# Running the Fourier branch inside the RG-LRU scan loop, with a recorded weight order and a fifth weight slot

## The chip, the cores and the metric

One Trainium2 chip, all 8 cores. Every core runs the same program on its own data: two context sequences of 256 tokens and one latent sequence of 1024 tokens; the cores exchange nothing. The metric is the device time of the slowest core in microseconds (us).

## What is computed

Two layers (DEPTH = 2) of a hybrid trunk, first for the context tokens (pass P, 512 tokens per core), then for the latent tokens (pass S, 1024 tokens per core). What matters of one layer:

```python
h = rmsnorm(x, p["norm1_g"]) * (1 + sc1) + sh1
z = h @ p["w_in"]                                    # 1024 -> 9216
zx, zg, zf, zc, zs, zgate = jnp.split(z, SPLIT_POINTS, axis=-1)
xc = dwconv1d(zx, p["lru_conv_w"], p["lru_conv_b"], LRU_PAD)
h_f, s_f = rglru_direction(xc, ..., False)           # gates r, i: block-diagonal 128x128
h_b, s_b = rglru_direction(xc, ..., True)            # a = exp(..r..), h = a*h + sqrt(1-a*a)*i*xc
y_a = (gelu(zg) * (h_f + h_b)) @ p["lru_out"]
y_b = fft2(zf (4 groups of 128 channels), axes=(tokens, channels)).real @ p["fourier_out"]
y_c, y_d = conformer branch, short-conv branch
x = x + g1 * (sum_k sigmoid(zgate_k) * y_k) @ p["w_o"]
x = x + g2 * ConvFFN(rmsnorm(x))                     # 1024 -> 2*2816, 3x3 depthwise, -> 1024
```

## The kernel before

Activations lie channel-major in SBUF: 128 channels on the partitions, tokens along the free axis, in tiles `t` of 512 tokens (NT = 1 in pass P, 2 in pass S). The weights stream from HBM: `w_issue` loads them, about 1 MB a piece in bf16, into `ws` slots (NWS = 4) in the order of the list `wq`, always as far ahead as slots are free. The loads are issued on GpSimd's queue (POOL), in its program order; a load into a slot waits there until the matmuls that read the slot's previous weight are done.

There is no scheduler. `S.op` appends each operation to its engine's list in the order in which the Python code runs and adds the semaphore waits that its buffers need; each engine then executes its list in order. What an engine overlaps follows from that order alone. Buffers come from first-in-first-out pools: 8 PSUM banks `ps`, 18 scratch tiles `tmp`, 6 `pad`, 4 `dg` (diagonal matrices for convolutions), 2 `ut`.

A layer runs the stages norm1, geluzg, lru, fft, outA, outB, conf, ..., wo, norm2, ffnup, ffndown. The change concerns two of them:

- **lru** loops over 8 chunks `c` of 128 channels. For one chunk PE projects it (8 matmuls per token tile, `ps<-hT,ws`), ACT copies the result into `pad`, PE convolves (4 matmuls per tile, `ps<-pad,dg`), ACT makes `xc` out of it, PE multiplies it by the gates' blocks (4 matmuls per tile, `ps<-tmp,ws` or `ps<-R,ws`), ACT applies tanh, exp and tanh, POOL squares, and ACT takes the square roots (`tmp<-tmp,consts`), at the end of the chunk's ACT work. DVE then does the scans: for each direction and tile two elementwise operations and a scan, and for the second direction two more (L279, L289, L713). During this stage 14 tiles of the big buffer `R1` join the scratch pool (`lru_extra`), so `R` in a row is often a scratch tile.
- **fft** follows when all 8 chunks are recorded. PE projects 4 groups (weight `in4`), ACT copies them. Then, per group (and in pass S per half of the output tokens, 8 pieces in all), stage 1 multiplies by the 128-point cosine and sine (`ps<-cs128t,tmp`), DVE casts that from PSUM into `ut` (L774), and stage 2 multiplies by the token-axis DFT (`ps<-d256t,ut` in pass P, `ps<-ws,ut` with two streamed weights `dftc`, `dfts` in pass S). ACT copies the result to `act2`, which only outB reads.

In **ffndown** each half of the outputs needs three weights at once (`w_get` of `down`, list `dsl`): three slots are held, one is left.

Of the kernel before, what the change touches and what calls it, by code (L numbers as in the profile page):

```python
# [6 lines left out]
F32 = mybir.dt.float32  # L7
# [145 lines left out]
def build_nc():  # L153
# [31 lines left out]
    with ExitStack() as ctx:  # L185
# [13 lines left out]
        NWS = 4  # L199
# [3 lines left out]
        NPAD = 6  # L203
# [3 lines left out]
        UTs = [sb("ut%d" % i, [128, 8, 256], BF16) for i in range(2)]  # L207
# [20 lines left out]
        ut_pool = FifoPool([Slot(Buf("ut%d" % i), UTs[i], "ut%d" % i) for i in range(2)])  # L228
        ps_pool = FifoPool([Slot(Buf("ps%d" % i), psb[i], "ps%d" % i) for i in range(8)])
        _xr = [R1[:, 1024 * j:1024 * (j + 1)].bitcast(F32) for j in list(range(8)) + list(range(16, 22))]  # L230
# [10 lines left out]
        _xal = [b_mg[j] for j in range(8)] + [b_a2[j] for j in range(4)] + [b_ffx[j] for j in range(2)]  # L241
# [124 lines left out]
        def w_get(name):  # L366
            i = wstate["next_get"]
            assert wq[i][0] == name, (wq[i][0], name)
            if i not in wstate["loaded"]:
                w_issue()  # L370
            assert i in wstate["loaded"], "no free weight slot for " + name
            wstate["next_get"] += 1
            slot = wstate["loaded"].pop(i)
            w_issue()
            return slot

        def w_free(slot):
            ws_pool.free(slot)
            w_issue()
# [67 lines left out]
        for kind in ("P", "S"):  # L447
            for l in range(DEPTH):
                build_wq(l, kind)

# [27 lines left out]
        def run_pass(kind):  # L478
# [121 lines left out]
            def layer(l):  # L600
# [15 lines left out]
                for g in (2, 3):  # L616
# [8 lines left out]
                    w_free(slot)  # L625
                S.phase = kind + str(l) + ":lru"
                alias_import()
# [117 lines left out]
                zfs = []  # L745
                for g in range(4):
                    zf = tmp_pool.alloc()
                    zfb = zf.t[:, :].bitcast(BF16)
                    for t in range(NT):
                        ps = ps_pool.alloc()  # L750
                        zmm(ps, slot, g, t)
                        act(zfb[:, tsl(t)], ps.t[:, :], AF.Copy, R=[ps.b], W=[zf.b])
                        ps_pool.free(ps)
                    zfs.append(zf)
                w_free(slot)
                nlt = NTOK // 128

                def fft_stage1(g):
                    zf = zfs[g]
                    zfb = zf.t[:, :].bitcast(BF16)  # L760
                    ut = ut_pool.alloc()
                    for lp in range(nlt // 2):
                        ps = ps_pool.alloc()

                        def f(h, ps=ps, lp=lp, zfb=zfb):
                            ins = None
                            for q in range(2):
                                lt = 2 * lp + q
                                ins = h.matmul(ps.t[:, q * 256:(q + 1) * 256], lhsT=zfb[:, lt * 128:(lt + 1) * 128],
                                               rhs=cs128[:, :], start=True, stop=True)  # L770
                            return ins
                        S.pe_log.append((S.phase, 2))
                        S.op("pe", f, reads=[zf.b, b_cs], writes=[ps.b])
                        S.op("dve", lambda h, ps=ps, lp=lp, ut=ut: h.tensor_copy(  # L774
                            out=ut.t[:, 2 * lp:2 * lp + 2, :], in_=ps.t[:, :].rearrange("p (a b) -> p a b", a=2)),
                            reads=[ps.b], writes=[ut.b])
                        ps_pool.free(ps)
                    return ut

                if P:  # L780
                    for g in range(4):
                        ut = fft_stage1(g)
                        ps = ps_pool.alloc()
                        for sq in range(2):
                            pairs = []
                            for lt in range(2):
                                pairs.append((ut.t[:, 2 * sq + lt, 0:128], d256[:, lt, 0:256]))
                                pairs.append((ut.t[:, 2 * sq + lt, 128:256], d256[:, lt, 256:512]))
                            mm((ps, ps.t[:, sq * 256:(sq + 1) * 256]), pairs, R=[ut.b, b_d256])
                        act(act2[:, g, 0:512], ps.t[:, :], AF.Copy, R=[ps.b], W=[b_a2[g][0]])  # L790
                        ps_pool.free(ps)
                        ut_pool.free(ut)
                else:
                    for hh in range(2):
                        dc = w_get(tag + "dftc%d" % hh)
                        ds = w_get(tag + "dfts%d" % hh)
                        for g in range(4):
                            ut = fft_stage1(g)
                            ps = ps_pool.alloc()
# [328 lines left out]
```

How the kernel before makes its waits and increments, by code:

```python
                def body(h, e=e):  # L117
                    sem_e = self.esem[e]
                    for waits, fn, dsem in self.q[e]:
                        for (s, v) in waits:
                            h.wait_ge(s, v)
                        if dsem is not None:
                            for ins in fn(h):
                                ins.then_inc(dsem, 16)
                        else:
                            fn(h).then_inc(sem_e, 1)
                    for (s, v) in self.pending[e]:
                        h.wait_ge(s, v)
```

## Time and profile before

| | us |
|---|---|
| profiled execution, slowest core: time | 3624.53 |
| its span from the first to the last instruction | 3622.8 |
| the other cores' spans | 3603.4 to 3621.2 |
| two runs timed apart from it | 3898.75 and 4050.16, median 3974.46 |
| busy in the span: PE / DVE / ACT / POOL | 2791.4 / 1183.6 / 1120.6 / 1009.2 |

The trace is that of core 0 of one execution. In rows of the timeline the first number is the start in us, the second the busy time; then come engine, line, operation, output tile <- inputs, shapes and the number of instructions merged into the row; in brackets stands how long the engine was idle before and whom it waited for. PE is TensorE, DVE VectorE, ACT ScalarE.

### The profile page before, as it was taken

How to read it: one execution, taken by the hardware profiler on the slowest of the kernel's cores; microseconds unless marked ns; L12 is line 12 of the kernel's file. 1: busy time of each engine (PE TensorE's matmuls, PEld its weight loads, DVE VectorE, ACT ScalarE, POOL GpSimd, SP SyncE). 2: the span in 40 equal slices, each digit the busy share in tenths (PEclk: the TensorE clock that was granted, in tenths of full speed). 3: DMA queues.
4: the chain of work that ended last, by engine and by line, in shares of the span. 5: the costliest groups of instructions: out<-in, count | busy, mean ns of one | idle time of the engine just before them, and what ended most of it. 6: DMA issues, size and time to landing. Idle time of an engine off the chain costs nothing.

```text
span 3622.8 us, 36505 instructions; the slowest of 8 cores (3603.4 to 3622.8 us)
## 1 busy us (share of the span) xinstructions
PE 2791.4 (77%) x12048; PEld 1207.5 (33%) x12048; DVE 1183.6 (33%) x1598; ACT 1120.6 (31%) x1642; POOL 1009.2 (28%) x888
## 2 busy tenths in 40 slices
PE   5559878557879735569789799985459979699985
PEld 2223333213333311234334344432124434244442
DVE  1352422144242125733144311113762224511112
ACT  1551322164222137712132311105841132311112
POOL 2224257121427203301301344301310310244410
PEclk9669999867999968799999899997679989899997
DMA  9537599643686441145135222224025404322221
GB/s 167 79 47 105 83 123 147 86 56 59 89 120 89 74 104 20 28 65 84 22 55 71 27 36 36 32 35 56 12 38 82 68 14 65 51 35 36 36 35 53
DMA packets 268039, 227.99 MB, mean 63 GB/s; under 512 B 21200, under 2 KB 257232, under 8 KB 267728
## 3 DMA queue, kind: packets, MB, share of 16 engines
q0 software_dynamic: 262496, 212.16, 40.8%
q1 hardware_dynamic: 5360, 13.51, 1.0%
q8 instruction: 101, 1.65, 0.2%
q14 instruction: 82, 0.67, 0.1%
HBM read 431.46 MB, written 6.32 MB: 121 GB/s over the span
## 4 chain that ended last, share of the span: by engine, by line
PE 68%; DVE 10%; ACT 9%; issue 5%; DMA 5%; POOL 2%; SPq 0%; DVEq 0%; ACTq 0%; POOLq 0%
PE ps L297 67%; ACT tmp L275 3%; DVE tmp L279 3%; DMA ws<-w_mod 2%; ACT R L275 2%; DMA ws<-ffn_down 2%; ACT tmp L274 2%; DVE ut L774 2%; DVE tmp L544 1%; ACT L275 1%; DMA ws<-w_in 1%; DVE pad L996 1%; DVE tmp L289 1%; DVE R L713 1%; DVE tmp L713 1%
## 5 line engine op out<-in xcount | busy, mean ns | idle before, releaser
L297 PE MATMUL ps<-hT,ws 128*128 128x512 bf16 x5568 | 1298.3, 388 | 93.8 <-ACT hT L275 82.2
L297 PE MATMUL ps<-pad,dg 128*128 128x512 bf16 x2856 | 699.7, 400 | 244.5 <-ACT pad L274 183.3
L297 PEld LDWEIGHTS ps<-hT,ws 128*128 128x128 bf16 x5568 | 553.7, 100 | 792.7 <-issue 171.1
L297 PE MATMUL ps<-R,ws 128*128 128x512 bf16 x2480 | 592.8, 389 | 100.1 <-DMA ws<-ffn_down 68.2
L297 PEld LDWEIGHTS ps<-pad,dg 128*128 128x128 bf16 x2856 | 279.5, 100 | 641.7 <-issue 344.6
L297 PEld LDWEIGHTS ps<-R,ws 128*128 128x128 bf16 x2480 | 245.2, 100 | 418.0 <-issue 142.6
L275 ACT ACTIVATE tmp<-ps,dpl 128x512 f32<-128x512 f32 x316 | 212.0, 681 | 466.0 <-PE ps L297 465.7
L519 POOL TENSOR_TENSOR dg<-identb,ppt 128x384 bf16<-128x384 bf16 (+2 forms) x224 | 303.8, 1379 | 0.0
L306 POOL DMA_DIRECT2D ws<-w_in x72 | 63.7, 886 | 827.4 <-PE ps L297 824.8
L274 ACT ACTIVATE pad<-ps 128x512 bf16<-128x512 f32 x228 | 134.7, 597 | 397.2 <-PE ps L297 321.9
L275 ACT ACTIVATE tmp<-ps,ppt 128x512 f32<-128x512 f32 (+1 forms) x186 | 124.9, 686 | 383.0 <-PE ps L297 378.5
L297 PE MATMUL ps<-tmp,onesb 128*128 128x512 bf16 x168 | 61.5, 532 | 203.6 <-ACT tmp L274 203.4
L996 DVE CAST pad<-ps 128x512 bf16<-128x512 f32 x132 | 91.8, 695 | 378.7 <-PE ps L297 352.7
L306 POOL DMA_DIRECT2D ws<-ffn_up x88 | 79.2, 906 | 463.5 <-PE ps L297 463.4
L289 DVE SCALAR_TENSOR_TENSOR R<-ps,ppt,tmp 128x512 bf16<-128x512 f32 x132 | 99.1, 751 | 334.0 <-PE ps L297 316.5
L279 DVE TENSOR_TENSOR tmp<-tmp 128x512 f32<-128x512 f32 x108 | 88.2, 816 | 323.1 <-ACT tmp L274 232.8
L274 ACT ACTIVATE tmp<-xT 128x512 bf16<-128x512 f32 x120 | 70.8, 623 | 380.5 <-DVE xT L289 353.8
L289 DVE SCALAR_TENSOR_TENSOR tmp<-tmp,ps 128x512 f32<-128x512 f32 x144 | 99.0, 688 | 181.5 <-PE ps L297 96.3
L275 ACT ACT_TABLE_LOAD x93 | 119.3, 1283 | 115.8 <-PE ps L297 73.8
L275 ACT ACTIVATE R<-ps,ppt 128x512 f32<-128x512 f32 (+1 forms) x90 | 59.5, 685 | 269.8 <-PE ps L297 258.6
L279 DVE TENSOR_TENSOR R<-R,tmp 128x512 bf16<-128x512 bf16 (+1 forms) x182 | 132.5, 728 | 20.1 <-DVE tmp L289 1.4
L519 POOL TENSOR_TENSOR dg<-identb,dpl 128x1152 bf16<-128x1152 bf16 x64 | 117.1, 1854 | 33.0 <-PE ps L297 32.9
(98 smaller groups left out, 1934.3 us busy)
## 6 DMA issues: line engine op xcount, KB each, us to landing
ws<-w_in POOLq DMA_DIRECT2D x72, 1024.0 KB, 11.5
ws<-ffn_up POOLq DMA_DIRECT2D x88, 512.0 KB, 7.7
ws<-w_mod POOLq DMA_DIRECT2D x24, 1024.0 KB, 16.1
ws<-ffn_down POOLq DMA_DIRECT2D x16, 1024.0 KB, 9.1
ws<-lru_out POOLq DMA_DIRECT2D x8, 1024.0 KB, 8.3
ws<-w_o POOLq DMA_DIRECT2D x8, 1024.0 KB, 8.5
ws<-ffn_down POOLq DMA_DIRECT2D x8, 768.0 KB, 12.0
ws<-fourier_out POOLq DMA_DIRECT2D x4, 1024.0 KB, 8.9
```

Source lines behind the costliest of these rows:

```text
L274: return h.activation(out=out, in_=in_, func=func, scale=scale)
L275: return h.activation(out=out, in_=in_, func=func, bias=bias, scale=scale)
L279: S.op(eng, lambda h: h.tensor_tensor(out=out, in0=in0, in1=in1, op=op), reads=R, writes=W)
L289: S.op("dve", lambda h: h.scalar_tensor_tensor(out=out, in0=in0, scalar=scalar, in1=in1, op0=op0, op1=op1), reads=R, writes=W)
L297: ins = h.matmul(ps.t[:, :] if not isinstance(ps, tuple) else ps[1], lhsT=l, rhs=r, start=(start and i == 0), stop=(stop and i == n - 1))
L306: return [h.dma_start(out=o, in_=i) for (o, i) in pairs]
L519: S.op("pool", lambda h: h.tensor_tensor(out=dg.t[:, 0:ntaps, :], in0=ident[:, :].unsqueeze(1).to_broadcast([128, ntaps, 128]), in1=wap.un ...
L544: S.op("dve", lambda h, rs=rs: h.reciprocal(out=rs.t[:, :], in_=rs.t[:, :]), reads=[rs.b], writes=[rs.b])
L713: S.op("dve", lambda h, o_=o_, a0_=a0_, a1_=a1_, init=init: h.tensor_tensor_scan(out=o_, data0=a0_, data1=a1_, initial=init, op0=ALU.mult, ...
L774: S.op("dve", lambda h, ps=ps, lp=lp, ut=ut: h.tensor_copy(out=ut.t[:, 2 * lp:2 * lp + 2, :], in_=ps.t[:, :].rearrange("p (a b) -> p a b", ...
L996: S.op("dve", lambda h, ps=ps, pv=pv, t=t: h.tensor_copy(out=padv2(pv.t, t, 1, 1), in_=v2(ps.t[:, :])), reads=[ps.b], writes=[pv.b])
```

## The change

Four things change; the arithmetic and the number of instructions on PE stay the same.

1. The fft stage becomes a generator, `fft_gen`. The lru loop resumes it once after each chunk's operations are recorded (twice after chunk 0, so that the projection and the first piece follow chunk 0). In pass S its 8 pieces thus stand behind chunks 0 to 7, in pass P its 4 pieces behind chunks 0 to 3.
2. `build_nc` runs twice. The first run records in which order the weights are asked for (`recorded`), the second uses that order for `wq`.
3. The buffers are cut anew: `ws` 4 to 5, `pad` 6 to 5, `ut` 2 to 1.
4. `act2` is now written during lru, so its four tiles leave the scratch of lru (14 extra tiles become 10), and four `tmp` tiles hold the projected groups meanwhile.

```diff
-        NWS = 4
+        NWS = 5
-        NPAD = 6
+        NPAD = 5
-        UTs = [sb("ut%d" % i, [128, 8, 256], BF16) for i in range(2)]
+        UTs = [sb("ut%d" % i, [128, 8, 256], BF16) for i in range(1)]
-        _xr = [R1[:, 1024 * j:1024 * (j + 1)].bitcast(F32) for j in list(range(8)) + list(range(16, 22))]
+        _xr = [R1[:, 1024 * j:1024 * (j + 1)].bitcast(F32) for j in list(range(8)) + list(range(20, 22))]
...
         def w_get(name):
+            recorded.append(name)
...
+        wq_defs = dict(wq)
+        recorded = []
+        if order is not None:
+            wq[:] = [(n_, wq_defs[n_]) for n_ in order]
...
+                def fft_gen():
...
+                    slot = w_get(tag + "in4")
...
+                    w_free(slot)
+                    yield
...
+                    if P:
+                        for g in range(4):
+                            ut = fft_stage1(g)
...
+                            yield
+                    else:
+                        for hh in range(2):
+                            dc = w_get(tag + "dftc%d" % hh)
+                            ds = w_get(tag + "dfts%d" % hh)
+                            for g in range(4):
+                                ut = fft_stage1(g)
...
+                                if g < 3:
+                                    yield
+                            w_free(dc)
+                            w_free(ds)
+                            yield
...
+                fg = fft_gen()
...
                         for h__ in hb:
                             tmp_pool.free(h__)
+                        next(fg, None)
+                        if c == 0:
+                            next(fg, None)
                     w_free(slot)
                 w_free(bd)
+                for _ in fg:
+                    pass
...
-                S.phase = kind + str(l) + ":fft"
-                slot = w_get(tag + "in4")
...
```

On PE, in the lru and fft stages of pass S, layer 0 (the last two chunks and the beginning of fft), stood before:

```order
L297 MATMUL ps<-hT,ws 128x512 x16
L297 MATMUL ps<-pad,dg 128x512 x8
L297 MATMUL ps<-R,ws 128x512 x8
L297 MATMUL ps<-hT,ws 128x512 x16
L297 MATMUL ps<-pad,dg 128x512 x8
L297 MATMUL ps<-tmp,ws 128x512 x8
L297 MATMUL ps<-hT,ws 128x512 x64
L769 MATMUL ps<-cs128t,tmp 128x256 x8
L297 MATMUL ps<-ws,ut 128x512 x16
```

On PE, in the same pass and layer, now stand these rows for chunk 0 (its convolution first), the projection of the groups, and chunk 1:

```order
L297 MATMUL ps<-pad,dg 128x512 x8
L297 MATMUL ps<-tmp,ws 128x512 x8
L297 MATMUL ps<-hT,ws 128x512 x64
L676 MATMUL ps<-cs128t,R 128x256 x8
L297 MATMUL ps<-ws,ut 128x512 x16
L297 MATMUL ps<-hT,ws 128x512 x16
L297 MATMUL ps<-pad,dg 128x512 x8
L297 MATMUL ps<-R,ws 128x512 x8
L676 MATMUL ps<-cs128t,R 128x256 x8
L297 MATMUL ps<-ws,ut 128x512 x16
```

Before, a chunk's gate matmuls were followed at once by the next chunk's projection (`hT,ws` x16); now stage 1 and stage 2 of a Fourier piece stand between the two.

On DVE, in pass S, layer 0, the end of chunk 7 and the beginning of fft stood before as:

```order
L289 SCALAR_TENSOR_TENSOR tmp<-tmp 128x512
L279 TENSOR_TENSOR tmp<-tmp,R 128x512
L713 SCALAR_TENSOR_TENSOR R<-tmp,pgt 128x512
L279 TENSOR_TENSOR R<-R 128x512 x2
L289 SCALAR_TENSOR_TENSOR tmp<-tmp 128x512
L279 TENSOR_TENSOR tmp<-tmp 128x512
L713 SCALAR_TENSOR_TENSOR R<-R,tmp 128x512
L279 TENSOR_TENSOR R<-R 128x512 x2
L774 CAST ut<-ps 128x512 x32
```

On DVE, in the same pass and layer, now stand between two chunks (the end of one chunk, its piece's casts, the first scan of the next chunk):

```order
L289 SCALAR_TENSOR_TENSOR tmp<-tmp,R 128x512
L279 TENSOR_TENSOR tmp<-tmp 128x512
L819 SCALAR_TENSOR_TENSOR tmp<-tmp 128x512
L279 TENSOR_TENSOR tmp<-tmp 128x512
L279 TENSOR_TENSOR R<-R,tmp 128x512
L681 CAST ut<-ps 128x512 x4
L289 SCALAR_TENSOR_TENSOR R<-R,tmp 128x512
L279 TENSOR_TENSOR R<-R 128x512
L819 SCALAR_TENSOR_TENSOR tmp<-tmp,pgt,R 128x512
```

The 32 casts that stood behind all 8 chunks now stand in fours, each four behind the scans of the chunk that precedes its piece. (The row form SCALAR_TENSOR_TENSOR at L713 and L819 is the scan.)

On POOL, at the end of ffnup and the beginning of ffndown of a pass S layer, the loads stood before as:

```order
L306 DMA ws<-ffn_down 128x6x512
L979 MEMSET pad 128x1200
L980 MEMSET pad 128x1200
L519 TENSOR_TENSOR dg<-identb,ppt 128x1152 x2
L979 MEMSET pad 128x1200
L980 MEMSET pad 128x1200
L519 TENSOR_TENSOR dg<-identb,ppt 128x1152 x2
L306 DMA ws<-ffn_down 128x8x512 x2
L306 DMA ws<-ffn_down 128x6x512
L306 DMA ws<-w_in 128x8x512 x2
```

On POOL, at the same place, they now stand as:

```order
L306 DMA ws<-ffn_down 128x8x512
L1020 MEMSET pad 128x1200
L1021 MEMSET pad 128x1200
L531 TENSOR_TENSOR dg<-identb,ppt 128x1152 x2
L1020 MEMSET pad 128x1200
L1021 MEMSET pad 128x1200
L531 TENSOR_TENSOR dg<-identb,ppt 128x1152 x2
L306 DMA ws<-ffn_down 128x8x512
L306 DMA ws<-ffn_down 128x6x512
L306 DMA ws<-w_in 128x8x512 x2
```

The first two weights of the second half of ffndown (128x8x512) are now issued before ffndown begins, and only the third (128x6x512) waits for a slot that the first half holds.

## Rows read from the trace of the kernel before

**Rows 1.** The page, part 4: the chain that ended last, by engine.

```profile
PE 68%; DVE 10%; ACT 9%; issue 5%; DMA 5%; POOL 2%; SPq 0%; DVEq 0%; ACTq 0%; POOLq 0%
```

**Rows 2.** Busy time by stretch: lru and fft, layer 0, of P and S.

```profile
core 0: us, PE busy (x) PEld busy (x) DVE busy (x) ACT busy (x) POOL busy (x), PEclk, DMA share, GB/s
143.00:251.00 108.00, 58.53 (x152) 18.70 (x152) 67.18 (x113) 78.14 (x106) 34.50 (x34) 0.66 0.19 29
251.00:266.00 15.00, 9.59 (x43) 5.97 (x44) 5.26 (x8) 1.79 (x3) 0.00 (x0) 0.50 0.85 119
...
1371.00:1544.00 173.00, 82.12 (x312) 30.94 (x312) 118.04 (x128) 137.16 (x199) 56.93 (x50) 0.78 0.16 25
1544.00:1607.00 63.00, 40.12 (x186) 18.86 (x187) 22.41 (x33) 4.18 (x7) 1.75 (x2) 0.89 0.29 46
```

**Rows 3.** Timeline of ACT: square roots of chunks in P0, S0, S1.

```profile
150.96 1.33 ACT L275 ACTIVATE tmp<-tmp,consts 128x512 f32<-128x512 f32 x2
163.78 1.33 ACT L275 ACTIVATE tmp<-tmp,consts 128x512 f32<-128x512 f32 x2
...
242.24 1.33 ACT L275 ACTIVATE tmp<-tmp,consts 128x512 f32<-128x512 f32 x2
...
1386.69 2.56 ACT L275 ACTIVATE tmp<-tmp,consts 128x512 f32<-128x512 f32 x4
...
1488.67 2.56 ACT L275 ACTIVATE tmp<-tmp,consts 128x512 f32<-128x512 f32 x4
...
1529.76 1.95 ACT L275 ACTIVATE tmp<-tmp,consts 128x512 f32<-128x512 f32 x3
...
2522.17 2.56 ACT L275 ACTIVATE tmp<-tmp,consts 128x512 f32<-128x512 f32 x4
...
2666.01 1.95 ACT L275 ACTIVATE tmp<-tmp,consts 128x512 f32<-128x512 f32 x3
```

**Rows 4.** Timeline, S0: first casts and first stage 2 of fft, start of outA.

```profile
1544.29 3.07 DVE L774 CAST ut<-ps 128x512 bf16<-128x512 f32 x4
...
1547.82 5.27 PE L297 MATMUL ps<-ws,ut 128*128 128x512 bf16 x16 [12.04 <-DVE ut L774]
...
1606.77 1.89 PE L297 MATMUL ps<-R,ws 128*128 128x512 bf16 x8
```

**Rows 5.** Timeline, S0: convolutions of chunks 0 and 5, projection of chunk 6.

```profile
1370.86 0.60 ACT L274 ACTIVATE pad<-ps 128x512 bf16<-128x512 f32 x1 [0.39 <-PE ps L297]
1371.60 1.89 PE L297 MATMUL ps<-pad,dg 128*128 128x512 bf16 x8 [0.89 <-ACT pad L274]
...
1472.13 3.57 PE L297 MATMUL ps<-pad,dg 128*128 128x512 bf16 x8 [9.08 <-ACT pad L274]
...
1479.85 3.61 PE L297 MATMUL ps<-hT,ws 128*128 128x512 bf16 x16 [0.75 <-ACT R L275]
```

**Rows 6.** Timeline, P0: convolution, projection, first casts, stage 2, start of outA.

```profile
152.92 1.87 PE L297 MATMUL ps<-pad,dg 128*128 128x512 bf16 x4 [4.34 <-ACT pad L274]
...
183.60 3.02 PE L297 MATMUL ps<-hT,ws 128*128 128x512 bf16 x8
...
250.73 1.48 DVE L774 CAST ut<-ps 128x512 bf16<-128x512 f32 x2
252.47 1.87 PE L297 MATMUL ps<-d256t,ut 128*128 128x256 bf16 x8 [6.56 <-DVE ut L774]
...
266.22 2.67 PE L297 MATMUL ps<-R,ws 128*128 128x512 bf16 x8
```

**Rows 7.** PE idle before matmuls with a weight, by releaser: us, times.

```profile
  DMA ws<-ffn_down: 68.2, 5
...
  DMA ws<-w_in: 3.9, 2
```

**Rows 8.** Timeline, S0: loads and matmuls at the half of ffndown.

```profile
2387.01 1.69 POOL L306 DMA_DIRECT2D ws<-ffn_down  x2 [44.91 <-PE ps L297]
...
2400.75 4.61 PE L297 MATMUL ps<-R,ws 128*128 128x512 bf16 x12 [14.29 <-DMA ws<-ffn_down]
```

More of the change, by code:

```diff
@@ L150, in free, with build_nc @@
         self.free_list.append(it)
-def build_nc():
+def build_nc(order=None):
     nc = bass.Bass("TRN2", target_bir_lowering=False)
@@ L227, in build_nc @@
         dg_pool = FifoPool([Slot(Buf("dg%d" % i), dgs[i], "dg%d" % i) for i in range(NDG)])
[L228 removed]
+        ut_pool = FifoPool([Slot(Buf("ut%d" % i), UTs[i], "ut%d" % i) for i in range(1)])
         ps_pool = FifoPool([Slot(Buf("ps%d" % i), psb[i], "ps%d" % i) for i in range(8)])
[L230 removed]
+        _xr = [R1[:, 1024 * j:1024 * (j + 1)].bitcast(F32) for j in list(range(8)) + list(range(20, 22))]
         lru_extra = [Slot(Buf("xtmp%d" % i), _xr[i], "xtmp%d" % i) for i in range(len(_xr))]
@@ L239, in build_nc @@
                 for j in range(22)]
-        _xal = [b_mg[j] for j in range(8)] + [b_a2[j] for j in range(4)] + [b_ffx[j] for j in range(2)]
+        _xal = [b_mg[j] for j in range(8)] + [b_ffx[j] for j in range(2)]
         def alias_import():
@@ L366, in w_get @@
         def w_get(name):
+            recorded.append(name)
+            if order is None:
+                slot = ws_pool.alloc()
+                dma_load("pool", slot.b, wq_defs[name](slot.t))
+                wstate["next_get"] += 1
+                return slot
             i = wstate["next_get"]
@@ L449, in build_nc @@
                 build_wq(l, kind)
+        wq_defs = dict(wq)
+        recorded = []
+        if order is not None:
+            wq[:] = [(n_, wq_defs[n_]) for n_ in order]
+            assert len(wq) == len(wq_defs)
         def mod_steps(l):
@@ L741, in layer @@
                 alias_export()
-                S.phase = kind + str(l) + ":fft"
-                slot = w_get(tag + "in4")
[L745 to L799, printed above, removed]
-                            pairs = []
-                            for lt in range(8):
-                                pairs.append((ut.t[:, lt, 0:128], dc.t[:, lt, :]))
-                                pairs.append((ut.t[:, lt, 128:256], ds.t[:, lt, :]))
-                            mm(ps, pairs, R=[ut.b, dc.b, ds.b])
-                            act(act2[:, g, tsl(hh)], ps.t[:, :], AF.Copy, R=[ps.b], W=[b_a2[g][hh]])
-                            ps_pool.free(ps)
-                            ut_pool.free(ut)
-                        w_free(dc)
-                        w_free(ds)
@@ L810, in layer @@
-                for g in range(4):
-                    tmp_pool.free(zfs[g])
                 S.phase = kind + str(l) + ":outA"
@@ L1051, in build_nc @@
         build_nc.pe_log = S.pe_log
+        build_nc.order = recorded
         S.emit()
@@ L1111 @@
     if "nc" not in _NC_CACHE:
-        _NC_CACHE["nc"] = build_nc()
+        build_nc()
+        _NC_CACHE["nc"] = build_nc(order=list(build_nc.order))
     nc = _NC_CACHE["nc"]
```

70 lines of the change are left out of this document (69 added, 1 removed).

## Prediction

> **What bounds the kernel now.** I read the page first: the chain that ended last is PE for 68%, DVE and ACT for 10% and 9%, DMA for 5% [rows 1]. Averages hide the stages, so next the windows of the two stages that the change touches, in layer 0 of both passes [rows 2]. Lru in pass S lasts 173 us with ACT busy 137.16, DVE 118.04 and PE 82.12; fft behind it takes another 63 us with PE busy 40.12, DVE 22.41, ACT 4.18. In pass P fft's own tail is only 15 us. So pass S has 63 us per layer in which ACT is idle, and an lru stage in which PE is half idle. That is the room for an overlap; whether it can be used depends on the queues.
>
> The timeline of lru gives the rhythm. I mark a chunk by the start of its square roots, the last of its ACT work and the release of its scans: in S0 chunk 0 at 1386.69 and chunk 7 at 1529.76, so (1529.76 - 1386.69)/7 = 20.44 us a chunk; in S1 (2666.01 - 2522.17)/7 = 20.55; in P0 163.78 - 150.96 = 12.82 [rows 3]. ACT sets this: DVE's scans of chunk c run while ACT is already at chunk c+1. PE feeds that overlap early: the projection of chunk 6 starts at 1479.85, right behind the gate matmuls of chunk 5 and 8.8 us ahead of chunk 5's square roots at 1488.67 [rows 3, 5].
>
> **The change part by part.** *The moved Fourier pieces.* The rows of the order show the decisive thing. On DVE the casts of a piece stand behind the scans of their chunk; on PE stage 2, which reads all of the piece's casts, stands ahead of the next chunk's projection. Every engine takes its list in order, so stage 2 waiting for the casts holds the projection, convolution and gate matmuls of chunk c+1, and ACT, which waits for these, has nothing of chunk c+1 to do. The trace has this wait once per layer already: PE stood 12.04 us before the first stage 2 for DVE's casts, behind the scans of chunk 7 [rows 4]. There nothing was queued behind but fft; now it happens after every chunk that has a piece. The page "PSUM — Partial Sum Buffer" of the Trainium skill, section "Engine vs sequencer instructions", says that matmuls start and complete in program order and that VectorE's queue is strict first-in-first-out. This case's trace agrees, by that 12.04 us; were it otherwise, the sum would be that of the rival "overlap" below, which is worked out from rows.
>
> So a chunk's steps, which overlapped, now follow one another. In pass S, from square roots to square roots:
> - roots to casts: 1544.29 - 1529.76 = 14.53 (the scans of chunk 7, with nothing beside them) [rows 3, 4]
> - casts to stage 2: 1547.82 - 1544.29 = 3.53 [rows 4]
> - stage 2: 5.27, begun after an idle stretch [rows 4]
> - projection of the next chunk: 3.61 [rows 5]
> - end of projection to convolution: about 0.95: the last pad copy starts 0.74 before the convolution (1371.60 - 1370.86) [rows 5], plus some 0.2 from PE's end to ACT's start, my estimate
> - convolution to roots: 1386.69 - 1371.60 = 15.09, from chunk 0, where a warm PE had nothing beside it [rows 3, 5].
>
> The sum is 42.98 us a chunk in place of 20.44: +22.54, seven times, +157.8 us. Against that, the tail goes: before, outA's first matmul came 1606.77 - 1529.76 = 77.0 us after the roots of chunk 7 [rows 3, 4]; after, 14.53 + 3.53 + 5.27 = 23.3, which saves 53.7. Pass S thus loses 157.8 - 53.7 = 104 us in layer 0, and about the same in layer 1, whose chunk takes 20.55: 208 in all. Stage 1 and the projection of the groups cost nothing: they stand behind the gate matmuls, where PE was idle for 9.08 us per chunk [rows 5] and will be idle for longer.
>
> Pass P has four pieces, behind chunks 0 to 3, so four intervals grow. Roots to casts 250.73 - 242.24 = 8.49; casts to stage 2 1.74; stage 2 1.87; projection 3.02; again 0.95; convolution to roots 163.78 - 152.92 = 10.86 [rows 3, 6]. That is 26.9 in place of 12.8: +14.1, four times, +56. The tail shrinks from 266.22 - 242.24 = 23.98 to about 8.7 (outA needs the last scan), -15.3 [rows 3, 6]. Net +41 per layer, 82 for two.
>
> *ACT's and DVE's extra work.* The result copies (0.6 us) and casts (3.07 us a piece in pass S [rows 4]) are the same as before; on ACT the copy stands beside the projection. DVE's casts are in the sums above.
>
> *Scratch and `ut`.* 24 scratch tiles remain during lru (18 and 10, less 4 for the projected groups) against 32, and one `ut` against two. With 19 tiles a chunk in pass S, a chunk would reach into the previous chunk's tiles; but as chunks now follow one another, those are free. Nothing. If the chunks did overlap, this would bring a wait back. Five pads in place of six: in ffnup, which takes two pads and two `dg` a step, a cleared pad now waits for the convolution two steps back; the diagonals built right behind it on POOL wait for that already (four `dg`), so nothing again.
>
> *Five weight slots and the recorded order.* The order of requests changes only in lru and fft; the new one has `in4`, `dftc0` and `dfts0` loaded before chunk 0. Elsewhere the fifth slot brings a load one step forward. PE stood 68.2 us in five waits for `ffn_down` and 3.9 us in two for `w_in` [rows 7]. At the half of ffndown two loads of 1 MB and 0.75 MB were issued at 2387.01, and PE went on at 2400.75, 13.74 later, having been idle 14.29 [rows 8]. Now the first of the two is there, and the other goes out alone. From below, its share of that time is 13.74 * 0.75/1.75 = 5.9; from above, it shares the DMA engines with the loads behind it and takes all but its 0.85 us earlier issue, 12.9. I take 8.5, near the middle, a saving of 5.2 at each of four such places (two passes, two layers): 21. Four times 14.29 leaves 11 of the 68.2 for the fifth wait, at the start of P0's ffndown; I take half of it, 5.5. With the 3.9 of `w_in` that makes 30 us; the ends are 4 * 0.85 + 3.9 = 7 and 68.2 + 3.9 = 72.
>
> **The sum.** +208 + 82 - 30 = +260 us (7.2%). The profiled execution took 3624.5, so its counterpart takes 3884. The two runs shown stand 9.7% above that execution by their median (3974.5) and 3.9% apart, which the trace doesn't explain; I set the time on the scale of that median, 3974.5 + 260 = 4234.
>
> **Bounds.** The unknown price is PE's clock in the new rhythm. Stage 2 took 5.27 after the idle stretch, with the granted clock over fft's window at 0.89, over lru's at 0.78 and over pass P's tail at 0.50, which is the 1.2 GHz level [rows 2, 4]. If PE keeps the high clock, stage 2 falls to 3.6: 1.7 less, 14 intervals, -23. If it stays at the low one, stage 2 and projection take twice their 3.6 (some +5), and convolution to roots 16.54, as 1488.67 - 1472.13 in chunk 5 [rows 3, 5], +1.45: about +6.3, 14 times, +88. With the DMA ends the difference lies between 260 - 23 - 42 = +195 and 260 + 88 + 23 = +371.
>
> **The rivals.**
> *Cold PE*: the order does what I say and PE is at 1.2 GHz in every piece and projection: +348, 3972 on the execution's scale, 4322 on the median's. For it: pass P's tail at 0.50. Against: in S0 the projections took 3.61, the high level, after gate matmuls [rows 5], and stage 2 goes directly before them.
> *Overlap*: the wait on the casts is short and fft vanishes behind the scans. The place is PE's wait before stage 2; it decides at a chunk of 20.44 + (77.0 - 23.3)/7 = 28.1 us, below which pass S gains. With chunks unchanged at 20.44 the tails are saved, 2 * 53.7 + 2 * 15.3 = 138, and with the 30 of the weights the time is 3456, or 3806 on the median's scale. For it speaks that PE idles 9.08 us in each chunk; against it, that the casts cannot start before 14.5 us after the roots, while PE wants to go on 8.8 us before them. The page "Perfetto Trace Analysis" of the Trainium skill, section "Optimization Strategy", says that interleaving regimes with different most-contended engines may improve performance; no run here shows it yet.
> *Weights dominate*: the fifth slot removes all 72 us of waits and pass P's lru waits on nothing: +218, 3843 or 4193.
>
> **Chances.** Forecast 0.82, cold PE 0.08, weights 0.05, overlap 0.05. The range has to hold both the median's scale (4169 to 4345 by the bounds) and an execution like the profiled one (3820 to 3995), because I can't tell from two runs which of them the next ones follow: 3820 to 4345. Only the overlap ends faster; a result within 2%, about what a measurement can tell from no change, would need a chunk of about 28 us: slower 0.92, same 0.03, faster 0.05.
>
> **What would show it.** Right: in pass S roots stand about 43 us apart, in pass P about 27 for the first four intervals; PE waits 15 us or more before each stage 2 for DVE `ut`, 8 times a layer; ACT waits for PE some 20 us a chunk; lru with fft lasts about 340 us in S0 in place of 236; the waits for `ffn_down` fall to about 40. Wrong: roots under 28 us apart, casts that start before a chunk's scans end, or waits on weights inside lru.

## The result, and the profile after

| | before | after |
|---|---|---|
| profiled execution, slowest core (us) | 3624.53 | 3930.31 |
| median of all runs timed (us) | 3857.49 (10 runs) | 3932.0 (11 runs) |
| ratio after/before | | 1.0834, 95% interval 1.0792 to 1.0877 |
| mean granted TensorE clock, slowest core | 0.887 | 0.854 |

The change makes the kernel 8.3% slower. Of before's runs most were disturbed by a lower clock on one die, which pulls its median up; the ratio leaves such runs out. Profile against profile the difference is 3930.31 - 3624.53 = +305.8 us, where the prediction had +260.

The chain that ended last, by engine, of the page of after (as [rows 1]):

```profile
PE 65%; DVE 13%; ACT 9%; issue 6%; DMA 4%; POOL 1%; SPq 0%; DVEq 0%; ACTq 0%; POOLq 0%
```

PE's waits, by line and releaser, of after: total us, times, longest:

```profile
PE ps L297 <- DVE ut L681: 463.0, 24, 23.6
...
PE ps L297 <- DMA ws<-ffn_down: 41.3, 5, 11.1
```

The casts' row of the same view of before:

```profile
PE ps L297 <- DVE ut L774: 84.2, 24, 12.2
```

Nothing else in after's list grew by more than a few tens of us: the lost time stands in front of stage 2, 24 times. (The casts' wait grew by 379 us, more than the 306 lost; the convolutions' wait for `pad` shrank, from 183.3 to 54.2.) In pass S that is one group of the page's part 5, as costly in waiting as it is cheap in work (line, engine, operation, out<-in; then busy, mean ns, and idle before):

```profile
L297 PE MATMUL ps<-ws,ut 128*128 128x512 bf16 x256 | 91.1, 534 | 349.0 <-DVE ut L681 349.0
```

256 matmuls are 16 pieces of 16, so 349.0/16 = 21.8 us of waiting for 5.7 us of work a piece. The busy windows of lru with fft, layer 0, of P and S (columns as in [rows 2]):

```profile
146.00:310.00 164.00, 63.46 (x196) 23.71 (x196) 72.70 (x120) 80.83 (x110) 35.10 (x34) 0.65 0.15 22
...
1450.00:1800.00 350.00, 124.31 (x481) 47.66 (x480) 133.81 (x160) 136.24 (x199) 54.72 (x54) 0.68 0.10 16
```

In pass S ACT has 136.24 us of work and DVE 133.81, about what lru and fft had together before [rows 2], but they now take 350 us: no work was added, and most of it now runs one engine after another. One chunk in the timeline of S0 in after shows why (as [rows 3 to 5]):

```profile
1545.56 0.72 ACT L275 ACTIVATE R<-R,consts 128x512 f32<-128x512 f32 x1
...
1560.59 3.07 DVE L681 CAST ut<-ps 128x512 bf16<-128x512 f32 x4
...
1563.91 6.04 PE L297 MATMUL ps<-ws,ut 128*128 128x512 bf16 x16 [23.24 <-DVE ut L681]
...
1569.79 3.62 PE L297 MATMUL ps<-hT,ws 128*128 128x512 bf16 x16
...
1570.05 0.60 ACT L274 ACTIVATE R<-ps 128x512 bf16<-128x512 f32 x1 [21.92 <-PE ps L297]
...
1574.30 1.89 PE L297 MATMUL ps<-pad,dg 128*128 128x512 bf16 x8 [0.89 <-ACT pad L274]
...
1589.44 0.72 ACT L275 ACTIVATE tmp<-tmp,consts 128x512 f32<-128x512 f32 x1
```

Read downward it is one chain: the square roots start at 1545.56, the scans end and the casts start at 1560.59, stage 2 has stood 23.24 us for them, only then can PE project the next chunk, and ACT, idle for 21.92 us, gets the next chunk's data. The next square roots come at 1589.44, 43.9 us after the last. Before, they came every 20.44 us [rows 3].

### The profile page after: what moved, and what is told of

Its sections match the earlier page's. It is cut to its first block, busy times and chain, and to the rows that moved or that the text cites. A ratio compares the mean times of both kernels' runs of the same rounds, so it can differ in the third digit from the quotient of the medians.

```text
span 3928.8 us, 36587 instructions; the slowest of 8 cores (3906.2 to 3928.8 us)
## 1 busy us (share of the span) xinstructions
PE 2800.0 (71%) x12048; PEld 1205.7 (31%) x12048; DVE 1170.9 (30%) x1598; ACT 1121.8 (29%) x1642; POOL 1000.2 (25%) x887
## 4 chain that ended last, share of the span: by engine, by line
PE 65%; DVE 13%; ACT 9%; issue 6%; DMA 4%; POOL 1%; SPq 0%; DVEq 0%; ACTq 0%; POOLq 0%
PE ps L297 65%; DVE tmp L279 4%; ACT tmp L275 3%; DVE tmp L819 2%; DMA ws<-w_mod 2%; ACT L275 2%; ACT tmp L274 1%; DVE ut L681 1%; ACT R L275 1%; DVE tmp L556 1%; DMA ws<-ffn_down 1%; DVE R L279 1%; DVE tmp L289 1%; DVE R L819 1%; DVE pad L1037 1%
## 5 line engine op out<-in xcount | busy, mean ns | idle before, releaser
L297 PE MATMUL ps<-pad,dg 128*128 128x512 bf16 x2856 | 673.7, 390 | 102.7 <-ACT pad L274 54.2
L297 PE MATMUL ps<-R,ws 128*128 128x512 bf16 x2488 | 592.7, 388 | 104.7 <-DMA ws<-ffn_down 41.3
L275 ACT ACTIVATE tmp<-ps,dpl 128x512 f32<-128x512 f32 x340 | 227.1, 681 | 460.3 <-PE ps L297 460.0
L297 PE MATMUL ps<-ws,ut 128*128 128x512 bf16 x256 | 91.1, 534 | 349.0 <-DVE ut L681 349.0
L274 ACT ACTIVATE R<-ps 128x512 bf16<-128x512 f32 x88 | 51.8, 596 | 478.9 <-PE ps L297 478.1
L297 PEld LDWEIGHTS ps<-ws,ut 128*128 128x128 bf16 x256 | 31.9, 129 | 406.6 <-issue 399.3
L279 POOL TENSOR_TENSOR tmp<-tmp 128x512 f32<-128x512 f32 x56 | 58.9, 1052 | 370.6 <-ACT tmp L275 328.5
```

Source lines behind the costliest of these rows:

```text
L274: return h.activation(out=out, in_=in_, func=func, scale=scale)
L275: return h.activation(out=out, in_=in_, func=func, bias=bias, scale=scale)
L279: S.op(eng, lambda h: h.tensor_tensor(out=out, in0=in0, in1=in1, op=op), reads=R, writes=W)
L297: ins = h.matmul(ps.t[:, :] if not isinstance(ps, tuple) else ps[1], lhsT=l, rhs=r, start=(start and i == 0), stop=(stop and i == n - 1))
```

## The experiments

Each run below changes the changed kernel ("after") as its diff shows. A time called "profiled execution" is one execution; it stands beside 3930.31 and 3624.53. The kernel before, timed again beside them, had its lowest runs at 3628.95, 3627.65 and 3631.62.

**The buffers and the recorded order without the interleaving.** The generator is not resumed in the loop, so fft runs behind it as it did before.

```diff
-                        next(fg, None)
-                        if c == 0:
-                            next(fg, None)
```

> The new buffers (5 weight slots, 5 pads, 1 ut, 10 extra scratch tiles) and the recorded order, with fft back behind the scan loop. Theory (the order on PE and DVE costs the time, the buffers save some): the waits for ffn_down stay near 41 us (68 before), the chunk of pass S near 20.5 us, and the whole is 20 to 30 us faster than before, about 3597. Rival (the smaller buffers cost time): slower than before, chunks of pass S over 25 us.

Profiled execution: 3602.81 us, 22 to 26 below before; its cores' spans are 3577.1 to 3601.3 us, where before's were 3603.4 to 3622.8. The chunk of S0 is (1516.93 - 1373.81)/7 = 20.45 us. The roots of chunks 0 and 7 (timeline of ACT), then PE's waits:

```profile
1373.81 2.56 ACT L275 ACTIVATE tmp<-tmp,consts 128x512 f32<-128x512 f32 x4
...
1516.93 1.95 ACT L275 ACTIVATE tmp<-tmp,consts 128x512 f32<-128x512 f32 x3
```

```profile
PE ps L297 <- DVE ut L681: 85.8, 24, 12.4
PE ps L297 <- DMA ws<-ffn_down: 42.2, 5, 11.0
```

So the buffers and the order of the weights are worth a gain near the 30 us forecast, and the whole loss, some 328 us against this run, comes from where the pieces stand.

**The interleaving with the old buffers.**

```diff
-        NWS = 5
+        NWS = 4
-        NPAD = 5
+        NPAD = 6
-        UTs = [sb("ut%d" % i, [128, 8, 256], BF16) for i in range(1)]
+        UTs = [sb("ut%d" % i, [128, 8, 256], BF16) for i in range(2)]
...
```

> The interleaved order of the changed kernel with 4 weight slots, 6 pads and 2 ut as before. Theory (the order): chunks of pass S stay at 43 to 45 us, the waits for ffn_down go back to about 68, some loads of DFT weights become late; 3950 to 3990. Rival (the buffers): chunks of pass S back near 21 us, under 3700.

Profiled execution: 4005.5 us, above the 3950 to 3990 expected. PE's waits:

```profile
PE ps L297 <- DVE ut L681: 461.7, 24, 23.6
PE ps L297 <- DMA ws<-ffn_down: 71.0, 5, 18.3
PE ps L297 <- DMA ws<-w_in: 35.9, 6, 11.9
...
PE ps L297 <- DMA ws<-lru_out: 22.3, 2, 11.2
```

A second `ut` does not shorten the wait for the casts by anything (461.7 beside 463.0): it is not a buffer that stage 2 lacks. The 75 us over after are nearly the loads: 71.0 + 35.9 + 22.3 = 129.2 us of waits, in place of 41.3 + 18.0, some 70 more. So the new buffers, by these waits the fifth slot above all, are worth 75 us to the interleaved order; to the old one they were worth 22 to 26, together with the recorded order of the weights.

**The wait that the prediction had not seen.** In after, at the start of outA in S0 (POOL's load and PE's row that waits for it):

```profile
1790.11 0.94 POOL L306 DMA_DIRECT2D ws<-w_in  x1 [23.89 <-PE ps L297]
```

```profile
1800.65 3.57 PE L297 MATMUL ps<-hT,ws 128*128 128x512 bf16 x8 [9.37 <-DMA ws<-w_in]
```

Near the end of pass S's loop all five slots are taken (`bd`, `in1`, `dftc1`, `dfts1` and `lruout0`), and the last piece, recorded ahead of `w_free`, holds four of them until its stage 2 is done. The experiment gives `in1` and `bd` back ahead of the last piece; nothing reads them any more there.

```diff
+                        if c == 7:
+                            w_free(slot)
+                            w_free(bd)
                         next(fg, None)
...
-                    w_free(slot)
-                w_free(bd)
+                    if g == 0:
+                        w_free(slot)
```

> The changed kernel, with the slots of in1 and the gates' weights given back ahead of the last Fourier piece in place of behind it. Theory (18 us of waits for w_in at the start of outA in pass S come from loads that can only be issued when the last stage 2 is done): those two waits vanish, about 3912, 18 us faster than the changed kernel. Rival (the loads are slow for another reason): no difference, 3930.

Profiled execution: 3905.61 us, 24.7 below after, more than the 18.0 us of the two waits. No wait for `w_in` is left in the list, and outA runs on behind the last stage 2 in the timeline of S0:

```profile
1783.15 5.09 PE L297 MATMUL ps<-ws,ut 128*128 128x512 bf16 x16 [22.55 <-DVE ut L681]
1788.08 1.89 PE L297 MATMUL ps<-R,ws 128*128 128x512 bf16 x8
1789.81 1.89 PE L297 MATMUL ps<-hT,ws 128*128 128x512 bf16 x8
```

**Stage 2 without its wait.** To see whether the wait on the casts is the whole of it, stage 2 reads the projected group in place of `ut` (this kernel thus leaves stage 1's result unused; the numbers of matmuls and casts stay; pass P is changed alike).

```diff
-                                    pairs.append((ut.t[:, lt, 0:128], dc.t[:, lt, :]))
-                                    pairs.append((ut.t[:, lt, 128:256], ds.t[:, lt, :]))
-                                mm(ps, pairs, R=[ut.b, dc.b, ds.b])
+                                    pairs.append((zb[:, lt * 128:(lt + 1) * 128], dc.t[:, lt, :]))
+                                    pairs.append((zb[:, lt * 128:(lt + 1) * 128], ds.t[:, lt, :]))
+                                mm(ps, pairs, R=[zfs[g].b, dc.b, ds.b])
...
```

> The changed kernel, but stage 2 multiplies the projected group itself in place of the cast result of stage 1: the same number and shapes of matmuls, casts and copies, with no wait for the casts in stage 2 (the Fourier branch's numbers are others, so this part of the computation is changed). Theory (stage 2 waiting for the casts behind the scans): the wait DVE ut of 463 us is gone. Worked out further: the four PSUM banks of stage 1 are still held until the casts, and with 8 banks in turn the second convolution of the next chunk needs the first of them; so the chunk of pass S becomes about 31 us (first cast 15.8 after the roots, convolution and gates' chain 15), the one of pass P 13 to 15; in all about 3650. If the banks don't bind: chunk of pass S 22 to 24, about 3530. Rival (cold PE or extra work, not the wait): chunks stay over 40 us, over 3850.

Profiled execution: 3631.7 us; the chunk of S0 is (1595.34 - 1377.35)/7 = 31.14 us, as worked out beforehand. Stage 2 no longer waits, yet the chunk doesn't come back to 20.4, because another matmul now waits for the same casts (timeline, S0):

```profile
1486.36 3.07 DVE L681 CAST ut<-ps 128x512 bf16<-128x512 f32 x4
...
1487.19 1.86 PE L297 MATMUL ps<-pad,dg 128*128 128x512 bf16 x4 [9.95 <-DVE ut L681]
```

A convolution has no use for `ut`. What it needs is its PSUM bank, and that bank is one of the four in which stage 1 left its products until DVE casts them. The eight banks go round in the order in which they were freed, so a bank that waits behind the scans holds up whichever matmul comes to it next. There are thus two couplings from the casts to the scans' own matmuls, and the second shows only when the first is gone.

**The casts ahead of the scans.** If the trouble is that the casts stand behind the scans on DVE, recording the piece between a chunk's square roots and its scans takes it away; stage 2 still stands ahead of the next projection.

```diff
+                        next(fg, None)
+                        if c == 0:
+                            next(fg, None)
                         hf = [None] * NT
                         hb = []
...
-                        next(fg, None)
-                        if c == 0:
-                            next(fg, None)
```

> The changed kernel, with each Fourier piece recorded behind its chunk's square roots and ahead of its scans, stage 2 still right behind stage 1. Theory: DVE is idle before the roots, so the casts run there; stage 2 follows about 2 us before the roots, the next projection ends 7 us behind them, and with the convolution to roots of 15 the chunk of pass S becomes about 23.5 us (the first, with the projection of the groups, about 34). The tail goes. In all about 3535, 2.5% faster than before. Rival (DVE's extra work or ACT's copies set the pace, not the place of the casts): chunks over 30 us, over 3650.

Profiled execution: 3507.23 us, 423 below after, by moving three lines, and 28 below what was expected. PE's waits for the casts are 43.0 us in all, where after had 463.0. Behind the first interval of 33.4 us, with the four projections in it, the chunk is (1521.58 - 1388.49)/6 = 22.2 us. In the timeline of S0 the casts now slip in between stage 1's matmuls:

```profile
1424.12 0.38 PE L676 MATMUL ps<-cs128t,R 128*128 128x256 bf16 x2 [0.75 <-ACT tmp L275]
...
1424.61 0.69 DVE L681 CAST ut<-ps 128x512 bf16<-128x512 f32 x1 [0.30 <-PE ps L676]
...
1428.22 0.69 DVE L681 CAST ut<-ps 128x512 bf16<-128x512 f32 x1 [0.57 <-PE ps L676]
...
1429.16 4.96 PE L297 MATMUL ps<-ws,ut 128*128 128x512 bf16 x16 [1.12 <-ACT R L275]
...
1432.95 1.33 ACT L275 ACTIVATE R<-R,consts 128x512 f32<-128x512 f32 x2
```

In after the first cast started 15 us behind the roots; here the last one ends at 1428.91, 4 us ahead of the roots for which the scans wait, and stage 2 starts 1.12 us after PE's last work.

**Stage 2 a chunk later.** The other way to keep PE from waiting: the casts stay behind the scans, and a piece's stage 2 is recorded behind the next chunk's gate matmuls.

```diff
                                 ut = fft_stage1(g)
+                                leave()
+                                yield
+                                enter()
                                 ps = ps_pool.alloc()
...
-                                if g < 3:
-                                    leave()
-                                    yield
-                                    enter()
```

> The changed kernel, with stage 2 of a piece recorded one chunk later (behind the next chunk's gate matmuls), the casts still behind the scans. Theory with the PSUM banks, as in the run without the read of the casts: the next chunk's second convolution waits for the bank that the first cast gives back, so the chunk of pass S is about 31 us; the last stage 2 and the late loads of w_in stay at the tail; about 3660, not faster than before. Rival (only the semaphore wait of stage 2 mattered, banks don't): chunk 22 to 24 us, about 3565.

Profiled execution: 3596.58 us; the chunk of S0 is (1572.25 - 1377.25)/7 = 27.86 us. That the chunk gains on after's 44.1 but falls short of 20.4 was expected, for the banks' sake; the size (31, and 3660) and the place (the convolution) were not right. The gate matmuls wait, one bank at a time, 0.8 us apart as the casts go (timeline, S0):

```profile
1476.27 3.07 DVE L681 CAST ut<-ps 128x512 bf16<-128x512 f32 x4
...
1477.10 0.59 PE L297 MATMUL ps<-tmp,ws 128*128 128x512 bf16 x1 [8.89 <-DVE ut L681]
...
1477.89 0.58 PE L297 MATMUL ps<-tmp,ws 128*128 128x512 bf16 x1 [0.21 <-DVE ut L681]
1478.69 0.59 PE L297 MATMUL ps<-tmp,ws 128*128 128x512 bf16 x1 [0.21 <-DVE ut L681]
```

**Banks of their own.** The banks were so far inferred from who waits for whom. On top of the last kernel stage 1 gets four banks for itself while the scans run.

```diff
+                ps1_pool = FifoPool([ps_pool.free_list.pop(0) for _ in range(4)])
...
-                            ps = ps_pool.alloc()
+                            ps = ps1_pool.alloc()
...
-                            ps_pool.free(ps)
+                            ps1_pool.free(ps)
...
```

> The kernel with stage 2 one chunk later, and four PSUM banks set apart for stage 1 while the scans run, so that the other four banks never wait for a cast; the rest of the kernel is unchanged. If the banks are what held the gate matmuls in that run (first gate matmul behind 8.89 us for the casts, chunk of 27.86 us), the gate matmuls no longer wait for VectorE, the chunk of pass S falls to 22 to 24 us, and the profiled execution, at 2 x 8 x 4 = 64 us or so less in pass S and a little in pass P, comes to 3525 to 3550 us. Rival: the chunk is long because the casts stand behind the scans and the wait only shows at the gates. Then the chunk stays within 1 us of 27.9 and the time near 3597. Four banks for the scans' own matmuls are fewer than eight, so a wait of these for ScalarE may appear.

Profiled execution, on another chip: 3547.3 us, 49 below the kernel that shares the banks. The traces agree core by core: from the last scaling of pass P (the row `R<-tmp,consts,pgt` of ACT) to the end, in the main pass S, all 8 cores took 2329.2 to 2336.9 us there and take 2281.4 to 2288.4 here. Behind the first interval (32.05 us) the chunk is (1545.23 - 1408.25)/6 = 22.83 us, as expected. The gate matmuls run before the casts, and only stage 2, which needs them, waits (timeline, S0; PE, then DVE):

```profile
1465.21 0.58 PE L297 MATMUL ps<-tmp,ws 128*128 128x512 bf16 x1 [1.62 <-ACT R L275]
1466.69 1.16 PE L297 MATMUL ps<-tmp,ws 128*128 128x512 bf16 x2 [0.90 <-ACT tmp L275]
1468.74 0.59 PE L297 MATMUL ps<-tmp,ws 128*128 128x512 bf16 x1 [0.89 <-ACT R L275]
1473.91 6.06 PE L297 MATMUL ps<-ws,ut 128*128 128x512 bf16 x16 [4.58 <-DVE ut L681]
```

```profile
1470.59 3.07 DVE L681 CAST ut<-ps 128x512 bf16<-128x512 f32 x4
```

That settles the banks. With four banks left to them the scans' own matmuls do wait more for ACT, as was thought possible: 82.2 us for `tmp` and 49.1 for `R`, beside 20.3 and 9.8. The chunks of this kernel alternate between some 21 and 24 us (one of 26.3); why was not followed up.

**Both moves.** Casts ahead of the scans and stage 2 a chunk later, one step a chunk; the four groups are projected with chunk 0.

```diff
                                 ut = fft_stage1(g)
+                                leave()
+                                yield
+                                enter()
...
+                        next(fg, None)
                         hf = [None] * NT
...
-                        next(fg, None)
-                        if c == 0:
-                            next(fg, None)
```

> Both moves: the piece ahead of the scans, and stage 2 one chunk behind its stage 1; the projection of the groups alone with chunk 0. Theory: PE waits for no cast inside the scan loop, the chunk of pass S is 20.5 to 21.5 us (the first about 24), the tail holds the last casts and two stage 2; about 3505, 3.3% faster than before. Rival (PE, DVE or ACT together saturate): chunks of 23 us and more, over 3540.

> The kernel with the casts ahead of the scans and stage 2 one chunk later, again and timed against the kernel before. The single look gave 3482.0 us where the kernel before had 3624.5 in its profiled execution: a ratio of 0.961, 0.957 to 0.965.

Profiled execution: 3481.97 us. Timed on another chip: median 3521.81 over all its runs, ratio to before 0.9605, 95% interval 0.9509 to 0.9702. The chunk of S0 is (1500.08 - 1352.02)/7 = 21.15 us with a first interval of 24.34, and of all 24 waits for the casts three are left (28.9 us). What is left of pass S's tail is the last piece:

```profile
1518.18 5.97 PE L297 MATMUL ps<-ws,ut 128*128 128x512 bf16 x16 [12.84 <-DVE ut L681]
1523.98 1.89 PE L297 MATMUL ps<-R,ws 128*128 128x512 bf16 x8
```

The second profiled execution of this kernel, on the other chip, took 3521.81 us, 40 more than the first, and the traces put that into pass P: on the slowest core pass S took 2244.4 us, and 2244.0 in the first. Busy windows of the same 200 us of pass P, behind lru and fft, in the first and the second execution (columns as in [rows 2]; the third number from the end is the granted clock):

```profile
400.00:600.00 200.00, 163.99 (x728) 70.45 (x741) 56.65 (x83) 50.85 (x76) 101.66 (x112) 0.95 0.99 126
```

```profile
400.00:600.00 200.00, 170.00 (x650) 69.03 (x649) 56.43 (x82) 46.06 (x68) 74.08 (x83) 0.80 0.79 107
```

So the whole time of one execution can differ from another's by 40 us for the same kernel. Differences below that are read from the stages.

This kernel beats both before and after: it is some 410 to 450 us faster than after and 4.0% faster than before. The idea of the change was sound; its order was not.

**Two attempts at that tail.** First: the groups are projected ahead of the loop, so that a piece fits behind chunk 0 already, and in pass S the last stage 2 stands ahead of the last chunk's scans.

```diff
+                if not P:
+                    next(fg, None)
                 for g in (0, 1):
...
                         next(fg, None)
+                        if c == 7:
+                            next(fg, None)
                         hf = [None] * NT
```

> As the pipelined one, but in pass S the groups are projected ahead of the scan loop and the last stage 2 stands ahead of the last chunk's scans. Theory: the loop starts 14 us later, the whole tail of some 9 us and the waits for w_in at the start of outA (18 us in the changed kernel) go; about 3495, 3.5% faster than before. Rival (the projection of the groups is no longer hidden and costs more than the tail): at or above the pipelined one.

Median 3511.24 us, ratio 0.9622, 95% interval 0.9404 to 0.984: no gain is shown on the kernel it was to improve. The four projections, hidden before, now stand in the open: from pass P's last scaling to chunk 0's roots of S0 it takes 131.7 us (1258.31 to 1390.02), where it took 115.7 (1236.36 to 1352.02).

Second: the same, but only the first group is projected ahead of the loop and each other one a chunk ahead of its stage 1.

```diff
+                    def project(g):
...
-                    for g in range(4):
+                    for g in range(4 if P else 1):
+                        project(g)
...
                                 ut = fft_stage1(g)
+                                if hh == 0 and g < 3:
+                                    project(g + 1)
```

> The kernel with the casts ahead of the scans and stage 2 one chunk later, and with two further moves in pass S: the four groups are projected one at a time, each a chunk ahead of its stage 1, and the last stage 2 stands ahead of the last chunk's scans in place of behind the loop. If the projection of a group (4 x 16 x 0.23 = 15 us of TensorE at most, in chunks that have some 10 us free) hides, the wait of 12.84 us at the end of each pass S goes and some 5 us a layer are left over: about 3472 us, a ratio to before of 0.958. Rival: chunks 0 to 2 are crowded and give the gain back: 3482 or more, ratio 0.961 or above.

Median 3507.66 us, ratio 0.9587, 95% interval 0.95 to 0.9674. The tail is gone from the timeline of S0: outA waits for its own input, the last scan, and no longer for a cast.

```profile
1526.70 4.95 PE L297 MATMUL ps<-ws,ut 128*128 128x512 bf16 x16 [3.05 <-DVE ut L685]
1542.64 3.57 PE L297 MATMUL ps<-R,ws 128*128 128x512 bf16 x8 [10.98 <-DVE R L279]
```

From chunk 7's roots to outA it takes 1542.64 - 1527.42 = 15.2 us, in the kernel timed beside it 1561.35 - 1538.48 = 22.9. The two ratios' intervals overlap almost wholly, so the times by themselves show no gain; the traces do. The last scaling of pass P, in the first execution of the kernel with both moves and here:

```profile
1236.36 5.75 ACT L275 ACTIVATE R<-tmp,consts,pgt 128x512 f32<-128x512 f32 x8 [4.34 <-DVE tmp L279]
```

```profile
1259.72 5.75 ACT L275 ACTIVATE R<-tmp,consts,pgt 128x512 f32<-128x512 f32 x8 [4.34 <-DVE tmp L279]
```

From there to the end the slowest core takes 3480.4 - 1236.36 = 2244.0 and 3493.6 - 1259.72 = 2233.9 us. All 8 cores here lie between 2225.8 and 2233.9, all cores of the two executions with both moves between 2239.8 and 2266.3. Pass S is some 10 us shorter, the 5 us a layer that were forecast.

## Why the prediction was right, and where its sum fell short

The sign and the mechanism were right: in-order queues, stage 2's wait ahead of the next projection, a chunk's steps one after another. The forecast signs are there: roots 43 us apart (44.1), pass P 27 ((262.69 - 153.91)/4 = 27.2), PE waiting 15 us or more before each stage 2 (21.8 in pass S on average; in pass P only 8.07 at the first, then about 16), lru with fft 340 us in S0 (1789.39 - 1442.78 = 346.6, from chunk 0's convolution to outA), ACT idle 20 us a chunk (21.92), `ffn_down`'s waits about 40 (41.3). The kernel without interleaving (3603) and the two with one or the other move (3507 and 3597) show that the lost time comes from this order.

The other two rivals did not come. "Cold PE" would have had projections at twice 3.61 us and 16.54 from convolution to roots; in after these are 3.62 and 1589.44 - 1574.30 = 15.14. "Weights dominate" would have removed all waits for `ffn_down`; 41.3 us are left. One bound has a slip: some 5.5 and 1.45 are 7.0 a chunk and not 6.3, so +88 should be +98, the upper bound +381 and the price of "cold PE" +358; the forecast does not hang on it.

Between the starts of chunk 0's roots in each layer, before and after, the trace gives the size stage by stage:

| stretch | measured | forecast | difference |
|---|---|---|---|
| start to P0's chunk 0 | 150.96 to 153.91: +3.0 | 0 | +3.0 |
| P0 to P1 | +28.4 | +26 | +2 |
| P1 to S0 | +39.8 | +36 | +4 |
| S0 to S1 | 1135.5 to 1252.7: +117.2 | +99 | +18 |
| S1 to the end | +117.6 | +99 | +19 |
| sum | +306 | +260 | +46 |

(A forecast line is the layer's +41 or +104 less its share of the 30 us.) Pass P was sized well. In pass S two terms of the sum were too small:

- *The weights.* "With the 3.9 of `w_in` that makes 30 us" counted `w_in`'s waits as gone. In after they are 18.0 us, 9.4 of them at the start of outA in S0. The prediction let the fifth slot only bring loads forward; it did not count which weights hold all five at the end of the loop, and that the next `w_in` is issued only when the last stage 2 is done. Giving two slots back early gained 24.7 us, about half of the missing 46; 18.0 of it are the two waits, the rest was not traced.
- *The chunk.* 44.13 us ((1766.80 - 1457.88)/7) where 42.98 were summed: 1.15 too little, seven times a layer, 16 us over both. Roots to casts took 15.03 in place of 14.53, stage 2 5.88 in place of 5.27 (1569.79 - 1563.91). And one interval, from chunk 3 to 4, is 46.46: POOL has three loads ahead of the memset of the next `pad`, the first of which waits for PE, and ACT's copy into `pad` waits for the memset. The prediction followed the moved pieces on PE and DVE and left out that their loads stand on POOL's queue too. The rows (timeline of after, S0):

```profile
1614.37 0.94 POOL L306 DMA_DIRECT2D ws<-dftc  x1 [25.51 <-PE ps L297]
...
1617.03 1.14 POOL L742 MEMSET pad<- 128x1200 bf16 x1
...
1618.26 1.29 ACT L274 ACTIVATE pad<-ps 128x512 bf16<-128x512 f32 x2 [3.74 <-POOL pad L742]
```

- *The rest*, 9 us at the start and in pass P by the table, was not looked into. In the first 100 us, ahead of lru, the granted clock was 0.95 in before and 0.85 in after.

The step "Stage 1 and the projection of the groups cost nothing" came out right for after, but for a reason that it did not give. Their matmuls do lie in idle time; their PSUM banks do not come free until the casts. In after stage 2's wait covers this. Had only that wait been taken away, the chunk would have stayed at 28 to 31 us.

The rival "overlap" was worked out as 3456 with the chunk at 20.44; the kernel with both moves has a chunk of 21.15 and 3482 in its first execution. So that rival was near in price and wrong only for this order. The page "Perfetto Trace Analysis" of the Trainium skill, section "Optimization Strategy", says that interleaving may improve performance; it did in that kernel (0.9605) and not in after (1.0834). Whether it gains depends on what the recorded order lets wait behind what.

The time itself, 4234, was set on the scale of a median of two runs; on the profiled execution's scale the same sum gave 3884, 1.2% below the 3930.31 and the 3932.0 that came. That choice of scale was the larger error by far: 4234 is 302 us too high, and the range holds the measured time only because its lower end was set for the other scale. The profiled execution, whose cores' spans lie within 20 us of each other (3603.4 to 3622.8), was the better base.

## What to carry to other kernels

On in-order engines an interleaving is judged by one question at every seam: does an instruction that waits stand ahead of the one that feeds the next step? Here the same pieces, instructions and buffers gave 8% slower with the producer (the casts) behind the long work (the scans) and the consumer (stage 2) ahead of what feeds the next step, and 4% faster with the producer ahead of the long work and the consumer one step later. Then ask it again of what is shared out in turn: the PSUM banks of the moved piece, the weight slots held at the end of the loop, and the memsets behind a load on POOL.

## What the runs showed of the hardware that was not expected

How long the same 16 matmuls of stage 2 take depends on what PE did before them, by more than the prediction's 5.27 to 3.6: 6.04 us in after, begun after 23.24 us of idling, and 3.61 us where they follow other work, in the timeline of the kernel with both moves (S0, second execution):

```profile
1529.65 3.61 PE L297 MATMUL ps<-ws,ut 128*128 128x512 bf16 x16 [0.75 <-ACT tmp L275]
```

The wait's length alone does not set it: above, 5.09 us stand behind a wait of 22.55 and 6.06 behind one of 4.58. The granted clock, the number before the last two in a row of busy windows, goes with it. Over S0's scans it is 0.68 in after (its row of the window 1450 to 1800 above) and 0.89 in that kernel:

```profile
1380.00:1540.00 160.00, 110.76 (x459) 45.64 (x458) 127.13 (x142) 135.17 (x198) 55.84 (x52) 0.89 0.17 27
```

Inside one chunk of after it is 0.50, which is the 1.2 GHz level, over the stretch in which PE waits, and 0.76 from the start of stage 2:

```profile
1545.00:1564.00 19.00, 0.09 (x1) 0.12 (x2) 15.61 (x19) 3.11 (x5) 2.02 (x2) 0.50 0.00 0
1564.00:1574.00 10.00, 9.40 (x32) 3.53 (x31) 0.00 (x0) 1.64 (x3) 0.00 (x0) 0.76 0.00 0
```

So a wait costs PE a second time, in the work behind it: 2.4 us of stage 2 here, beside 23 us of idling.
